# Input transfers merged, x turned pair by pair, chunk 0 rounded on two engines, 12 warming products for 19

### What is the reference?

```python
u = rmsnorm(x, norm_g)                       # x: 1024 x 1024
proj = u @ w_in                              # 12 column blocks of 1024
# b_a c_a xin_a z_a | val_b gate_b z_b | q_x z_x | g_a g_b g_x
ya = (silu(z_a) * b_a * causal_dwconv3(c_a * xin_a)) @ w_out_a
yb = silu(layernorm(causal_dwconv31(val_b * sigmoid(gate_b)) + conv_b_b)) * silu(z_b) @ w_out_b
k, v = split(rmsnorm(mem, mem_norm_g) @ w_kv)    # mem: 256 x 1024
yx = (silu(z_x) * softmax(q k^T / 16) v) @ w_out_x   # 4 heads
h = x + (sig(g_a) * ya + sig(g_b) * yb + sig(g_x) * yx) @ w_o
out = rmsnorm(h, final_g)
```

### What was edited?

The norm gains become 16 more columns of the tensor of x and come in its transfer. Chunk 0 and the memory come in one transfer each instead of two, the memory with rows 2p and 2p + 1 on partition p. Own and halo rows are turned pair by pair. ScalarE rounds all four pairs of x before it rounds a half of chunk 0; the other half is now rounded by VectorE, behind its first pair of remainders. The warming products are 12 instead of 19 (each is two instructions in the trace).

```diff
--- before.py
+++ after.py
@@ -134,7 +134,7 @@
 
 
 
-WARM_UP = 19
+WARM_UP = 12
 
 F32 = mybir.dt.float32
 F32R = mybir.dt.float32r
@@ -148,7 +148,7 @@
     return CHUNK_AT[(kind, n, 1)]
 
 
-def build(nc, x_own, x_halo, mem, weights, params, norm_gains, final_g, out):
+def build(nc, x_own, x_halo, mem, weights, params, final_g, out):
     from contextlib import ExitStack
 
     ctx = ExitStack()
@@ -183,9 +183,10 @@
         param = sbuf("param", [P, PC_END])
         eps = sbuf("eps", [P, 1])
         stat = sbuf("stat", [P, 40])
-        x_res = sbuf("x_res", [P, D])
-
-        gains = sbuf("gains", [P, 2 * KB])
+        x_gains = sbuf("x_gains", [P, D + 2 * KB])
+        x_res = x_gains[:, 0:D]
+        gains = x_gains[:, D:D + 2 * KB]
+
         diag = sbuf("diag", [P, P])
         halo_diag = sbuf("halo_diag", [P, HALO + 2])
         u_parts = sbuf("u_parts", [P, KB, 2 * WIN], F32R)
@@ -351,12 +352,10 @@
         lo_done = sem("lo_done")
         chunk_done = sem("chunk_done")
 
-        first_half_loaded = sem("first_half_loaded")
         own_loaded = sem("own_loaded")
         halo_loaded = sem("halo_loaded")
-        gain_loaded = sem("gain_loaded")
         param_loaded = sem("param_loaded")
-        mem_loaded = [sem(f"mem_loaded{b}") for b in range(MB)]
+        mem_loaded = sem("mem_loaded")
         final_loaded = sem("final_loaded")
         ident_done = sem("ident_done")
         fills = sem("fills")
@@ -474,16 +473,11 @@
                     sp.wait_ge(ln_squares_summed, 1)
                 sp.dma_start(raw_chunk(c), weights[c]).then_inc(raw_loaded[slot], 16)
 
-            sp.dma_start(x_res[:], x_own).then_inc(own_loaded, 16)
+            sp.dma_start(x_gains[:], x_own).then_inc(own_loaded, 16)
             sp.dma_start(halo_rows[0:HALO, :], x_halo).then_inc(halo_loaded, 16)
-            sp.dma_start(gains[:], norm_gains).then_inc(gain_loaded, 16)
-
-            sp.dma_start(raw[:, 0, first_half], weights[0][:, first_half]).then_inc(first_half_loaded, 16)
-            sp.dma_start(raw[:, 0, second_half], weights[0][:, second_half]).then_inc(raw_loaded[0], 16)
-            for c in range(1, MEMORY_AT):
+            for c in range(MEMORY_AT):
                 load(c)
-            for b in range(MB):
-                sp.dma_start(mem_rows[:, b, :], mem[b * P:(b + 1) * P, :]).then_inc(mem_loaded[b], 16)
+            sp.dma_start(mem_rows[:], mem.rearrange("(p b) d -> p b d", b=MB)).then_inc(mem_loaded, 16)
             load(MEMORY_AT)
             sp.dma_start(param[:], params).then_inc(param_loaded, 16)
             for c in range(MEMORY_AT + 1, CHUNKS):
@@ -555,7 +549,7 @@
             act.wait_ge(fills, 1)
             act.activation(warm, eps[:], ACT.Sqrt)
             act.wait_ge(own_loaded, 16)
-            act.activation(x_squares[:], x_res[:], ACT.Square, accum_out=sumsq[:, 0:1]).then_inc(own_squared, 1)
+            act.activation(x_squares[:], x_res, ACT.Square, accum_out=sumsq[:, 0:1]).then_inc(own_squared, 1)
             act.wait_ge(own_squared, 1)
             act.activation(rootms[:, 0:1], sumsq[:, 0:1], ACT.Sqrt, scale=1.0 / D, bias=eps[:]).then_inc(root_done, 1)
             act.wait_ge(halo_squared, 1)
@@ -570,21 +564,16 @@
                     act.activation(u_hi[:, at, :], u_turned(f)[:, i * WIN:(i + 1) * WIN], ACT.Copy,
                                    scale=gains[:, at:at + 1]).then_inc(u_hi_done, 1)
 
-            act.wait_ge(first_half_loaded, 16)
-            act.activation(w_hi[:, 0, first_half], raw[:, 0, first_half], ACT.Copy).then_inc(first_half_hi, 1)
-            act.wait_ge(gain_loaded, 16)
-            for f in range(2):
+            for f in range(KB // 2):
                 u_round(f)
             act.wait_ge(raw_loaded[0], 16)
             act.activation(w_hi[:, 0, second_half], raw[:, 0, second_half], ACT.Copy).then_inc(hi_done, 1)
             rounded[0] = 1
-            for f in range(2, KB // 2):
-                u_round(f)
             round_to(1)
 
             def mem_norm():
+                act.wait_ge(mem_loaded, 16)
                 for b in range(MB):
-                    act.wait_ge(mem_loaded[b], 16)
                     act.activation(mem_squares[:, b, :], mem_rows[:, b, :], ACT.Square,
                                    accum_out=mem_sumsq[:, b:b + 1]).then_inc(mem_squared, 1)
                 act.wait_ge(mem_squared, MB)
@@ -818,14 +807,14 @@
                                              scalar=gains[:, at:at + 1], in1=u_hi[:, at, :].bitcast(F32), op0=ALU.mult,
                                              op1=ALU.subtract).then_inc(u_lo_done, 1)
 
-            dve.wait_ge(gain_loaded, 16)
-            for f in range(2):
+            u_rest(0)
+            dve.wait_ge(raw_loaded[0], 16)
+            dve.tensor_copy(w_hi[:, 0, first_half], raw[:, 0, first_half]).then_inc(first_half_hi, 1)
+            for f in range(1, KB // 2):
                 u_rest(f)
             dve.wait_ge(first_half_hi, 1)
             dve.tensor_tensor(w_lo(0)[:, first_half], raw[:, 0, first_half], w_hi[:, 0, first_half].bitcast(F32),
                               ALU.subtract)
-            for f in range(2, KB // 2):
-                u_rest(f)
             low_part(w_lo(0)[:, second_half], raw[:, 0, second_half], w_hi[:, 0, second_half], hi_done, 1, lo_done)
             split[0] = 1
             split_to(1)
@@ -1198,13 +1187,10 @@
                 turned.then_inc(x_turned, 1)
 
             pe.wait_ge(diag_done, 1)
-            for f in range(2):
+            for f in range(KB // 2):
                 turn_own(f)
-            pe.wait_ge(halo_diag_done, 1)
-            for f in range(2):
-                turn_halo(f)
-            for f in range(2, KB // 2):
-                turn_own(f)
+                if f == 0:
+                    pe.wait_ge(halo_diag_done, 1)
                 turn_halo(f)
 
             def first_parts_ready(at):
@@ -1419,13 +1405,13 @@
         "mem": np.ascontiguousarray(inputs["mem"][0]),
         "weights": weight_stream(inputs),
         "params": channel_params(inputs),
-        "norm_gains": norm_gain_columns(inputs),
         "final_g": inputs["final_g"].reshape(1, D),
     }
+    gains = norm_gain_columns(inputs)
     in_maps = []
     for core in range(CORES):
         first = core * TOK
-        in_maps.append({"x_own": np.ascontiguousarray(padded[first + HALO:first + HALO + TOK]),
+        in_maps.append({"x_own": np.ascontiguousarray(np.concatenate([padded[first + HALO:first + HALO + TOK], gains], 1)),
                         "x_halo": np.ascontiguousarray(padded[first:first + HALO]), **shared})
 
     nc = bacc.Bacc("TRN2", target_bir_lowering=False, num_devices=CORES)
```

### Where does the old version spend its time?

How to read it: one execution, slowest core, us unless ns; L and a number is a source line. 1 busy time by engine, 2 the same in 40 slices (tenths; PEclk the granted TensorE clock), 3 DMA queues, 4 the chain that set the end, 5 groups by cost and what they waited for, 6 DMA issues and landing times.

```text
span 280.9 us, 4072 instructions; the slowest of 8 cores (280.0 to 280.9 us)
## 1 busy us (share of the span) xinstructions
PE 272.2 (97%) x1554; PEld 229.2 (82%) x1554; DVE 226.7 (81%) x273; ACT 207.2 (74%) x332; POOL 0.7 (0%) x6
## 2 busy tenths in 40 slices
PE   8989999999999999999999999999999999999992
PEld 8879999898998888899999878775856786548891
DVE  3276987998999999899899999999473692459973
ACT  4567989899999969677999496749675643735363
POOL 0000000000000000000000000000000000000000
PEclk9999999999999999999999999999999999999999
DMA  6999999999954877699999999577999999999002
GB/s 177 341 324 352 326 359 330 345 342 294 324 197 152 296 256 254 224 299 312 307 306 314 306 330 334 209 239 237 284 329 356 335 341 354 341 350 335 19 0 75
DMA packets 11728, 78.66 MB, mean 280 GB/s; under 512 B 1439, under 2 KB 1567, under 8 KB 2621
## 3 DMA queue, kind: packets, MB, share of 16 engines
q1 hardware_dynamic: 11709, 78.41, 83.5%
HBM read 77.88 MB, written 0.52 MB: 279 GB/s over the span
## 4 chain that ended last, share of the span: by engine, by line
PE 43%; DVE 25%; ACT 18%; issue 9%; DMA 3%; SPq 0%; DVEq 0%; ACTq 0%
DVE raw_low L775 11%; PE main L1090 10%; ACT tap_products L527 8%; PE main L1114 6%; PE main L1074 5%; PE main L1069 5%; PE main L1068 5%; ACT w_hi L541 5%; DVE conv_b L748 5%; PE main L1120 5%; DVE conv_b L764 3%; DMA raw<-weights 3%; DVE conv_a L899 1%; ACT conv_b L521 1%; PE turn L1159 1%
## 5 line engine op out<-in xcount | busy, mean ns | idle before, releaser
L775 DVE TENSOR_TENSOR raw_low<-raw,w_hi 128x2048 fp32r<-128x2048 f32 x51 | 115.7, 2286 | 11.2 <-ACT w_hi L541 11.2
L541 ACT ACTIVATE w_hi<-raw 128x2048 fp32r<-128x2048 f32 x51 | 96.5, 1910 | 14.8 <-PE main L1074 8.6
L527 ACT ACTIVATE tap_products<-glu,param 128x128 f32<-128x128 f32 x152 | 47.1, 394 | 8.0 <-DVE conv_b L748 8.0
L1068 PE MATMUL main<-w_hi,u_parts 128*128 128x512 f32 x128 | 52.5, 410 | 0.0
L1069 PE MATMUL main<-w_hi,u_parts 128*128 128x512 f32 x128 | 50.5, 394 | 0.0
L1074 PE MATMUL main<-raw_low,u_parts 128*128 128x512 f32 x120 | 33.2, 398 | 0.4 <-DVE raw_low L775 0.4
L1131 PEld LDWEIGHTS main<-u,raw 128*128 128x128 f32 x256 | 29.2, 191 | 0.4
L1131 PE MATMUL main<-u,raw 128*128 128x130 f32 x256 | 29.3, 275 | 0.0
L1069 PEld LDWEIGHTS main<-w_hi,u_parts 128*128 128x128 f32 x128 | 24.1, 188 | 5.7 <-issue 0.7
L1068 PEld LDWEIGHTS main<-w_hi,u_parts 128*128 128x128 f32 x128 | 24.1, 188 | 5.6 <-issue 0.7
L1074 PEld LDWEIGHTS main<-raw_low,u_parts 128*128 128x128 f32 x120 | 22.3, 188 | 6.7 <-DVE raw_low L775 1.7
(11 more groups left out here) (193 smaller groups left out, 364.0 us busy)
## 6 DMA issues: line engine op xcount, KB each, us to landing
raw<-weights SPq DMA_DIRECT2D x65, 1024.0 KB, 10.3
raw_after_a<-weights SPq DMA_DIRECT2D x3, 1024.0 KB, 14.6
raw_after_taps<-weights SPq DMA_DIRECT2D x3, 1024.0 KB, 14.9
raw<-weights SPq DMA_DIRECT2D x2, 512.0 KB, 8.5
mem_rows<-mem SPq DMA_DIRECT2D x2, 512.0 KB, 21.6
x_res<-x_own SPq DMA_DIRECT2D x1, 512.0 KB, 3.8
final_gain<-final_g SPq DMA_DIRECT2D x1, 512.0 KB, 15.8
out<-out_rows SPq DMA_DIRECT2D x2, 256.0 KB, 2.4
```

The costliest lines, as they stand in the source:

```text
L527: act.activation(tap_products[:, tap % 2, c, :], window, ACT.Copy, scale=weight).then_inc(tap_multiplied, 1)
L541: act.activation(w_hi[:, m % SPLIT_SLOTS, :], raw_chunk(n), ACT.Copy).then_inc(hi_done, 1)
L775: dve.tensor_tensor(w_lo(n), raw_chunk(n), w_hi[:, m % SPLIT_SLOTS, :].bitcast(F32), ALU.subtract).then_inc(lo_done, 1)
L1068: pe.matmul(into, rows_hi[:, at, rows], hi, start=at == 0, stop=False)
```

### How long did it take before?

| what | value |
|---|---|
| time, median of 3 (lowest to highest) | 283.02 us (282.84 to 283.55) |
| profiled execution: its own time | 282.65 us |
| profiled execution: span of the slowest core | 280.9 us (cores 280.0 to 280.9) |
| TensorE products busy | 272.2 us, 97% |
| VectorE busy | 226.7 us, 81% |
| ScalarE busy | 207.2 us, 74% |
| chain that ended last, by engine | PE 43%, DVE 25%, ACT 18%, issue 9%, DMA 3% |
| chain from 16.67 to 51.8 us | products of TensorE only |
| DMA, mean over the span | 280 GB/s |

### What was predicted before the run?

The prediction took VectorE's work before the first low product (16.67 us) as the bound, TensorE after it. Turning ending near 11.9 us, then chunk 0 and VectorE's work, gave 16.2 us, about 0.4 us off: 282.6 us, between 281.6 and 283.7 us.

### What happened to the run time?

Run time went up by 1.6%.

The changed kernel took 287.48 us, median of 6 executions, against 283.01 us for the kernel before, beside it. The ratio is 1.0155 with a 95% interval of 1.0131 to 1.0180: slower by about 4.4 us. (In some executions two or more cores ran slowed, with times up to 323 us, and the ratios leave those out.)

What follows compares the result with a forecast made beforehand.

Steps and rivals of the forecast that it cites:

- What VectorE gains before the first low product arrives nearly whole at the end: Start of the kernel: VectorE gains before 16.67 us should reach the end nearly whole, as the chain then stays on TensorE.
- The warming ends near 5.5 us, turning starts at about 6.55 us, once the diagonals exist, and ends near 11.9 us: TensorE's start: warming ends near 5.5 us instead of 8.20, turning starts at about 6.55 instead of 8.03, ending near 11.9.
- The third term: VectorE's work between turning's end near 11.9 us and the low product of chunk 0, likeliest at 16.2 us.
- Chunk 0 as one transfer lands at 10.9 to 11.4 us, its copy takes 0.6 to 1.2 us, the low product starts near 16.2 us: VectorE waits for chunk 0, then works 4.9 to 5.5 us, ending at 15.8 to 16.9 us; about 0.4 us come off.
- The way it could end slower: Warming on TensorE: seven fewer products keep the lower rate, turning takes 7.5 us not 5.3, time 284.1 us; slower 0.12.
- The remainders pay for the copy: On VectorE, earlier remainders offset the half-chunk copy moved there (0.6 to 1.2 us) and chunk 0's later landing.
- The memory transfer and the gains leave no wait on the chain: Input transfers: the memory transfer and the gains were to add no wait on the chain.

### Why was the prediction wrong?

The prediction was 282.6 us (281.6 to 283.7 us), a small gain; the kernel took 287.48 us, 1.55% more than before. **The main cause: 12 warming products are too few. With them TensorE stops at 5.7 to 6.6 us, and on half of the cores x and its halo come so late that the diagonal is begun only at 7.7 to 8.0 us. On those cores TensorE idles for 1.7 to 2.3 us, and its granted clock falls to the lower level (0.50, 1.2 GHz) in the turning, the products against the diagonal. On the two slowest it stays there for over 13 us, through the turning and the first high products. The first low product (with the remainders of chunk 0) then starts at 20.98 us instead of 16.67 us on the slowest core, which is 4.31 us of the 4.4 us that its span grew.** The kernel ends with its slowest core, and it is enough that one core is hit.

That too little warming is the cause is shown from both sides. On one chip the change as it is took 1.0150 times the time of before (1.0119 to 1.0180), and with 7 more products placed behind the arrival of x it took 1.0021 times (1.0000 to 1.0043). The old kernel with 12 products for 19 took 1.0075 times (1.0021 to 1.0128). The new kernel with 19 took 1.0052 times (1.0003 to 1.0102). The last two ratios are from a chip on which five of thirteen executions of before took 285.6 to 285.9 us and eight 282.4 to 283.2 us; against the eight they would be 1.013 and 1.009.

Step by step:

- *What VectorE gains before the first low product arrives nearly whole at the end.* The start of that product did arrive nearly whole, in both directions: from the slowest core of before to the slowest after, 4.31 us later gave 4.4 us more span; on core 4, 15.23 us against 16.67 us (1.44 us earlier) gave 279.2 us instead of 280.9 us. That VectorE sets it did not hold on the slowest core: the low part was ready at 20.36 us, and TensorE was still busy with the high products.
- *The warming ends near 5.5 us, turning starts at about 6.55 us, once the diagonals exist, and ends near 11.9 us.* This is the step that failed, in its start and more so in its length. The prediction's sum was 6.55 us, 5.3 us of turning and 4.3 us more, which is 16.2 us; on the slowest core it was 8.16, 8.44 and 4.38 us, which is 20.98 us. The late start is 1.6 us of the miss, and the turning at the lower clock 3.1 us. The third term agrees by luck: it was meant for VectorE's work and was filled by sixteen high products at the lower clock, 4.58 us instead of 2.5 us.
- *Why the start was wrong.* 6.55 us was read from one core, whose x was in use at 4.5 us. In the same trace of before, x came at 5.2 to 6.0 us on four other cores and the diagonal was begun as late as 7.94 us, while the 19 products ran there until 7.7 to 8.5 us. Every core of before went from warming to turning with 0.2 us of idle time at most. The metric goes by the slowest core, and the sum was made for a favoured one.
- *Chunk 0 as one transfer lands at 10.9 to 11.4 us, its copy takes 0.6 to 1.2 us, the low product starts near 16.2 us.* The landing was put too late: on core 4 VectorE began the copy at 9.40 us, so the chunk was there by then, and the copy took 0.69 us. On the two cores that kept their clock the low product started at 15.23 and 15.55 us, 1.4 and 0.6 us earlier than on the same cores before, where 0.4 us was forecast. The new order of turning and rounding is not what cost the time: with it, the old transfers and 19 products the ratio was 1.0015 (0.9984 to 1.0046).
- *The way it could end slower: seven fewer warming products leave TensorE at the lower rate, turning takes 7.5 us, and the time is 284.1 us.* It named the right place and the right effect, a turning at the lower rate, with too small a chance (0.12) and size. The way there was different on the slowest core: its warming products had come to the faster pace (4 instructions in the half microsecond before 5.0 us, 7 in the next), and the granted clock fell only after the idle stretch. The 12 and 17 that were read there as products are instructions, of which a product has two.
- *The remainders pay for the copy.* They do not bind on the slow cores: VectorE is idle for 0.8 to 1.5 us before each later pair there, behind the turning.
- *The memory transfer and the gains leave no wait on the chain.* This stays open. On the later of each two neighbouring cores, x was in use at 6.05 us on average with the transfers merged and at 5.44 us with them separate, and a later x makes the idle time longer.

The Trainium skill, "TensorE: Matmul & The Clock Gate", Part 1, says that the array's clock is at half rate by default and that activity releases it, at a point that varies from run to run. The trace agrees in this: 0.50 after the idle stretch, full again 5.4 us into the dense products, with cores of one execution differing. With 26 warming products the granted clock also fell on cores whose TensorE was busy in every window from 2 to 16 us.

Not settled: whether it is the idle time that costs the clock. With 12 products, all eight cores that stood idle for 1.6 us or more, in two executions, had it halved for 10 us or more. Of the other eight, five lost it for 7 to 10 us, with 1.4, 1.3, 0.6, 0.4 us and no idle time, and three kept it, with 1.2, 0.9 us and none. With 26 products and no idle time ahead of the turning it halved at 13.0 to 13.8 us on four cores of eight, and in the kernel before at 12.1 to 12.4 us on four (0.53 to 0.61 from 12 to 14 us). There it lay over products that had slack, and the first low product still started at 15.8 to 16.2 us. What the merged transfers add is open too: the two kernels with 19 products differ by 0.4%, within their intervals and on two chips.

### What carries over to other kernels?

Filler products should last until the last core's data are there, not only until the first core's are: read the arrival and the hand-over on all cores of the trace before shortening them, or tie the last of them to the arrival itself. More is not always better: with 26 in place of 12 the turning began only at 8.7 to 9.8 us and the time was about 285.8 us. A halved clock costs most where no slack lies over it, as here in the turning; look at the granted clock in the first 25 us of every core, and not at the mean, which was still 0.975 here. When cores of one execution begin to disagree, compare the slowest with the fastest of the same trace before comparing kernels.

### What did the runs show of the hardware?

- Neighbouring cores (0 and 1, 2 and 3, and so on) do not get their first transfer together. After the change x was in use at 6.05 and 4.90, 4.68 and 5.91, 4.46 and 5.77, and 6.00 and 4.58 us, one early and one late core in each pair, and which of them is late differs between executions. The two differ by 0.7 to 2.2 us in seven profiled executions and by 0.1 to 0.8 us in the eighth (the old kernel with 12 warming products). The Trainium skill, "HBM Reference", Specifications, says that the two cores of a domain share its bandwidth; the spread within each pair agrees with it, but no run here shows the sharing by itself.
- With gains, chunk 0 and memory merged, the later core of each pair had x in use at 5.48 to 6.62 us (five executions, mean 6.05 us); with separate transfers at 4.84 to 6.03 us (three executions, mean 5.44 us). The earlier cores changed little (4.55 and 4.51 us). The two groups differ in more than the transfers, and the chips were not the same.
- The granted clock reads 1.00 in the first windows although the pace of the warming changes: on the eight cores of before, 11 instructions from 2 to 4 us, 12 to 15 from 4 to 6 us, and up to 21 from 6 to 8 us. There the pace of the products is the better witness.
